# Projecting values only after the tokens have been weighted: an HGRN2 and differential attention layer on eight Trainium2 cores, rebuilt in head-wise units

## The chip, the cores and the metric

The kernel runs on all eight cores of one Trainium2 chip (trn2). The time is device microseconds of the slowest core. A core has TensorE (PE, matrix products; PEld is its weight load), VectorE (DVE), ScalarE (ACT), GpSimd (POOL) and SyncE (SP, which here only issues DMAs); the engines run their own instruction streams in order and wait for one another by semaphores. The cores don't exchange data: each owns 64 of the 512 latent tokens and computes whatever it needs of the others itself.

## What is computed

One layer of a diffusion backbone, width 2048, over 512 latent and 256 context tokens. The input projection has 8192 columns: for the recurrence q, two forget gates (forward, backward), i and g, for attention q, k and v, 1024 columns each.

```python
h = rmsnorm(x, norm1_g) * (1.0 + sc1) + sh1          # sc1, sh1 and four more from c_act @ w_ada
parts = jnp.split(h @ w_in, IN_SPLITS, axis=-1)      # q, f_fwd, f_bwd, i, g | q, k, v
# recurrence, 8 heads of 128, both directions, v_t is the part "i":
#   S_t = diag(f_t) S_{t-1} + k_t v_t^T, o_t = S_t^T q_t, k = 1 - f, f = lb + (1 - lb) sigmoid(z)
# attention, 8 heads, with 2-D rotary positions:
p1 = softmax(q1 @ k1.T * scale); p2 = softmax(q2 @ k2.T * scale)
o = (p1 - lam * p2) @ v
x = x + g1 * (jnp.concatenate([hg_lat, da_lat], -1) @ w_out)
x = x + g2 * peer(rmsnorm(x, norm2_g) * (1.0 + sc2) + sh2, w_query, sub_keys, u, v)
y = rmsnorm(x, final_norm_g)
```

`peer` picks 16 of 16384 experts for each of 8 query heads and token, and gathers their rows of two tables.

## The kernel before

The program is four blocks with a full wait between them.

**`modulation_and_input_projection`.** An *opening* streams 32 units of w_ada (1 MB each) and four units of w_in through a ring of six buffers, in the order of the list `OPENING`: eight modulation units, one projection unit, four times. TensorE multiplies a modulation unit (L631), turns the sum (L597), VectorE makes scale and shift of a quarter of the features and scales the tokens (L525 to L540), and TensorE runs a quarter of the first projection units once that quarter's low part `h_lo` is there. SyncE waits at L333 until a modulation unit has been read and at L335 until a projection unit has been split, before it overwrites the buffer.

Then come *heavy units*: 40 of 1 MB, four for each of the ten groups

```python
HEAVY = [(part, g) for part in ("f_maj", "f_min", "i", "k", "v") for g in range(2)]
```

A unit is four k-tiles of 128 rows by 512 columns. ScalarE copies its high part (L423), VectorE subtracts that for the low part (L548), and TensorE makes three products, high by high, high by low and low by high (L141 to L143, over the 512 latent tokens; L147 to L149, over 256 context tokens; `f_min` runs over 512 tokens in all and has none of the latter; L158 to L160 for i and v, with the tokens stationary). All 768 tokens are projected; ScalarE stores the results to HBM and later stages read them back. Every group is one of 512 columns, that is, of four heads.

Between heavy units stand 48 *light units* of half a megabyte, the columns of q, g and the attention's q for the core's own 64 tokens. They are loaded on ScalarE's own DMA queue (L449), split there and on GpSimd (L446, L386), and multiplied (L654, L655). The rest of w_ada (64 MB) is needed as sums over rows: SyncE loads it and VectorE multiplies and adds, 128x512 at a time (L571, L574).

**`key_value_projection_and_states`** runs the heavy units of k and v and, beside them, the gates, logs and scans of one head after the other (ScalarE, VectorE, GpSimd), turns the decayed keys on TensorE (L962) and multiplies them with the part i to the states (L972). It goes on with w_ada in half megabytes (L725 loads, L897 sums, two buffers).

**`mixers`** has no weights to project: levels of the recurrence inside the own tokens (L1301), rotated keys (L1282), attention scores (L1288, L1289), turned weights (L1354) and their product with v (L1322).

**`output_and_experts`** multiplies with w_out (L1563) and the query weights, both through a ring of twelve 1 MB buffers that is filled during the mixers, picks experts, gathers 64 + 64 times 64 rows per half (L1492) and sums them on VectorE (L1709, L1744).

## Time and profile before

| | |
|---|---|
| median of 3 runs | 1533.19 us (1533.06 to 1536.84) |
| the profiled execution | 1542.22 us |
| its slowest core, first to last instruction | 1540.7 us |
| the other cores | 1513.1 to 1534.9 us |
| TensorE busy | 994.2 us, 65% |
| VectorE busy | 836.0 us, 54% |
| ScalarE, GpSimd busy | 320.6 us, 473.3 us |
| moved by DMA | 389.47 MB, mean 253 GB/s |

A share over the whole span hides that the stages have different limits. So the profile is read by stretches: 0 to 188 us opening, 188 to 595 the heavy units with lights, 595 to 936 those of k and v with the states, 936 to 1028 mixers, from 1028 us on output and experts. A clock of 1 in the profile is 2.4 GHz. A matmul in full 32-bit floats shows as two records.

### The profile page before, as it was taken

To read this page: it belongs to the slowest core of one execution; us is meant where nothing else is said; L and a number is where in the kernel's file an instruction comes from. 1 tells how busy PE (TensorE), PEld (TensorE's weight loads), DVE (VectorE), ACT (ScalarE), POOL (GpSimd) and SP (SyncE) were. 2 spreads that over 40 slices of the span, in tenths; PEclk is the share of its full clock that TensorE was granted. 3 is DMA by queue.
4 is the path that set the end of the run, shared out by engine and by line. 5 is a ranking of instruction groups with operands and counts; after the bars stand their busy time and mean duration, and the time that the engine had idled before them with its cause. 6 is when DMAs were issued, how large, how long until landed. Compare 5 with 4: busy or idle time off the path is not lost. (4 is left out here: it accounts for less than half of the span.)

```text
span 1540.7 us, 14433 instructions; the slowest of 8 cores (1513.1 to 1540.7 us)
## 1 busy us (share of the span) xinstructions
PE 994.2 (65%) x4666; PEld 743.0 (48%) x4666; DVE 836.0 (54%) x997; ACT 320.6 (21%) x426; POOL 473.3 (31%) x278
## 2 busy tenths in 40 slices
PE   1577689989999999799989998897810000000005
PEld 0155578768788778578868886662300000000001
DVE  3222354366654414656634423713259988677776
ACT  4211222333322325234321202321100000000001
POOL 0000023333332333121200002700227768777730
PEclk9688888988889899899999998988965555555555
DMA  9777676587776643566554645589999999999994
GB/s 277 272 248 252 199 253 238 168 298 277 265 251 227 259 159 113 199 193 214 183 190 165 227 170 172 182 282 336 333 315 345 335 339 341 338 340 337 340 331 153
DMA packets 91578, 389.47 MB, mean 253 GB/s; under 512 B 9616, under 2 KB 28880, under 8 KB 56112
## 3 DMA queue, kind: packets, MB, share of 16 engines
q1 hardware_dynamic: 54000, 211.82, 41.3%
q0 software_dynamic: 18432, 134.23, 25.6%
q10 hardware_dynamic: 19072, 42.51, 8.1%
q8 instruction: 38, 0.62, 0.2%
q14 instruction: 36, 0.29, 0.1%
HBM read 369.61 MB, written 18.92 MB: 252 GB/s over the span
## 5 line engine op out<-in xcount | busy, mean ns | idle before, releaser
L386 POOL TENSOR_TENSOR light_parts<-arena,light_parts 128x1024 fp32r<-128x1024 f32 x48 | 124.2, 2588 | 457.1 <-ACT light_parts L446 457.1
L1612 PE MATMUL p_rows<-x_own,twice_identity 64*64 64x512 f32 x8 | 7.8, 1081 | 355.9 <-DVE h L1744 355.9
L141 PE MATMUL p_proj_bank<-h_hi,win_hi 128*128 128x512 f32 x384 | 165.9, 432 | 31.6 <-DVE win_lo L548 30.8
L1612 PEld LDWEIGHTS p_rows<-x_own,twice_identity 64*64 64x64 f32 x8 | 1.1, 203 | 361.4 <-issue 361.4
L1492 POOL DMA_INDIRECT ring<-in_u,expert x64 | 117.1, 1830 | 173.7 <-PE p_rows L1563 102.6
L1709 DVE SCALAR_TENSOR_TENSOR mod_scale<-ring,h 128x2048 f32<-128x2048 f32 x64 | 146.7, 2292 | 39.5 <-DMA ring<-in_u,expert 34.3
L142 PE MATMUL p_proj_bank<-h_lo,win_hi 128*128 128x512 f32 x384 | 160.9, 419 | 0.0
L1492 POOL DMA_INDIRECT ring<-in_v,expert x64 | 143.9, 2249 | 53.0 <-DVE mod_gate L1744 19.5
L143 PE MATMUL p_proj_bank<-h_hi,win_lo 128*128 128x512 f32 x384 | 159.8, 416 | 0.0
L158 PE MATMUL p_proj_bank<-win_hi,h_hi 128*128 128x512 f32 x384 | 157.5, 410 | 0.0
L159 PE MATMUL p_proj_bank<-win_hi,h_lo 128*128 128x512 f32 x384 | 156.0, 406 | 0.0
L160 PE MATMUL p_proj_bank<-win_lo,h_hi 128*128 128x512 f32 x384 | 156.0, 406 | 0.0
L574 DVE SCALAR_TENSOR_TENSOR arena<-arena,c_act 128x512 f32<-128x512 f32 x135 | 142.3, 1054 | 17.8 <-DMA arena<-in_w_ada 5.0
L897 DVE SCALAR_TENSOR_TENSOR mod_acc<-mod_half,c_act,mod_acc 128x512 f32<-128x512 f32 x105 | 84.7, 806 | 59.2 <-DMA mod_half<-in_w_ada 51.3
L548 DVE TENSOR_TENSOR win_lo<-win_stage,win_hi 128x2048 fp32r<-128x2048 f32 x21 | 48.1, 2288 | 107.1 <-ACT win_hi L423 107.1
L141 PEld LDWEIGHTS p_proj_bank<-h_hi,win_hi 128*128 128x128 f32 x384 | 79.3, 207 | 55.2 <-issue 49.2
L1744 DVE SCALAR_TENSOR_TENSOR h<-ring,expert_weight,h 128x2048 f32<-128x2048 f32 x36 | 84.6, 2351 | 22.7 <-DMA ring<-in_v,expert 21.9
L158 PEld LDWEIGHTS p_proj_bank<-win_hi,h_hi 128*128 128x128 f32 x384 | 76.6, 199 | 22.8 <-issue 7.4
L143 PEld LDWEIGHTS p_proj_bank<-h_hi,win_lo 128*128 128x128 f32 x384 | 78.9, 206 | 17.9
L446 ACT ACTIVATE light_parts<-arena 128x1024 fp32r<-128x1024 f32 x48 | 50.9, 1059 | 163.2 <-PE p_mod_row L655 153.9
L160 PEld LDWEIGHTS p_proj_bank<-win_lo,h_hi 128*128 128x128 f32 x384 | 76.6, 199 | 16.1
L159 PEld LDWEIGHTS p_proj_bank<-win_hi,h_lo 128*128 128x128 f32 x384 | 76.6, 200 | 15.5
(264 smaller groups left out, 1720.2 us busy)
## 6 DMA issues: line engine op xcount, KB each, us to landing
arena<-in_w_ada SPq DMA_DIRECT2D x46, 1024.0 KB, 7.4
win_stage<-in_w_in SPq DMA_DIRECT2D x36, 1024.0 KB, 9.2
mod_half<-in_w_ada SPq DMA_DIRECT2D x56, 512.0 KB, 4.7
arena<-in_w_in ACTq DMA_DIRECT2D x48, 512.0 KB, 5.8
ring<-in_w_out SPq DMA_DIRECT2D x16, 1024.0 KB, 13.4
ring<-in_w_query SPq DMA_DIRECT2D x16, 1024.0 KB, 31.5
win_stage<-in_w_ada SPq DMA_DIRECT2D x12, 1024.0 KB, 14.7
opening_stage<-in_w_ada SPq DMA_DIRECT2D x10, 1024.0 KB, 14.5
```

The costliest lines, as they stand in the source:

```text
L141: mm(dst, hi[:, w], tok(k.h_hi), start=first, stop=False)
L142: mm(dst, hi[:, w], tok(k.h_lo), start=False, stop=False)
L143: last = mm(dst, lo[:, w], tok(k.h_hi), start=False, stop=final)
L158: mm(bank[c][:], k.h_hi[:, kt, tok], hi[:, w], start=kt == 0, stop=False)
L159: mm(bank[c][:], k.h_lo[:, kt, tok], hi[:, w], start=False, stop=False)
L160: last = mm(bank[c][:], k.h_hi[:, kt, tok], lo[:, w], start=False, stop=kt == KT - 1)
L386: nc.gpsimd.tensor_tensor(l_lo, light[:, l % LIGHT_STAGES], l_hi.bitcast(F32), ALU.subtract).then_inc(z["l_lo"], 1)
L574: v.scalar_tensor_tensor(sofar, w, c, sofar, ALU.mult, ALU.add).then_inc(z["acc"], 1)
L897: v.scalar_tensor_tensor(acc[:], w, c, acc[:], ALU.mult, ALU.add).then_inc(z["acc"], 1)
L1492: nc.gpsimd.indirect_dma_start(ring[row_place(n)][:], None, dram[table], bass.IndirectOffsetOnAxis(expert[:, pick:pick + 1], 0)).then_inc( ...
L1709: v.scalar_tensor_tensor(products[:], ring[row_place(pick)][:], 1.0, h2[:], ALU.mult, ALU.mult, accum_out=pre[:, pick:pick + 1]).then_inc( ...
L1744: v.scalar_tensor_tensor(acc[:], row[:], w, acc[:], ALU.mult, ALU.add).then_inc(z["y"], 1)
```

## The change

The sums over tokens that i and v enter, the recurrence's and the attention's, are linear in the values, and a value is a token times a weight matrix. The changed kernel makes, for every head, the weights that its 64 own tokens give to all 768 tokens, sums the token matrix itself with these weights, and multiplies the sum with the value columns of that head. So i and v are never projected for all tokens, no gate or key is stored to HBM, and there are no states. Five blocks take the place of four:

- **`opening`**: the ring of w_ada has five buffers of its own, and units 0 and 1 run in quarter steps further back. GpSimd adds high and low part to whole tokens, TensorE turns them tile by tile (six transposes into one place, `p_scores`), and ScalarE copies and stores them ("ht"). Tiles 8 to 15 stand behind the last modulation unit.
- **`gates_and_weights`**: 64 steps. A *unit* is now one head's 128 columns with all 16 k-tiles, still 1 MB, and a step is a quarter of it (L119 to L121, L127 to L129). A unit's result stays in PSUM and goes straight into its head's gates and scans. At the sixth step of a head TensorE multiplies decayed keys and query to weights (L811), at the eighth of each second head it makes the levels (L822), whose exponents GpSimd prepares in 24 small subtractions. The light units are no longer split: two products of full floats in 64-wide strips (L786). They and the rest of w_ada, now in loads of 128x1024, are both loaded on SyncE's queue (L485, L163), two buffers each.
- **`keys_and_weights`**: six more units of keys in 24 steps, with rotation, scores, softmax and turned weights of a head between them, and 48 loads of w_ada in the pattern 3, 3, 3, 3, 2, 2, 0, 0.
- **`weighted_sums`**: turned tokens and weights are read back and split; 32 slots, each 18 products over a k-tile (L1221 to L1223), and after each second one 16 products with value weights in 64-wide strips (L1236).
- **`output_and_experts`** has the same work as before.

```diff
-HEAVY = [(part, g) for part in ("f_maj", "f_min", "i", "k", "v") for g in range(2)]
-LIGHT_STAGES = 3
...
+def load_unit(sp, k, dram, n):
+
+    if n >= RAWS:
+        sp.wait_ge(k.z["used"], n - RAWS + 1)
+    sp.dma_start(k.raw[n % RAWS][:], dram["w_head"][n]).then_inc(k.raw_in[n % RAWS], 16)
...
+    def load(self, sp, dram, z, st, st_in, bias, bias_in, i):
+        j, kt = divmod(i, KT)
...
+        if i >= len(st):
+            sp.wait_ge(z["acc"], 17 * ((i - len(st)) // KT) + (i - len(st)) % KT + 1)
+        sp.dma_start(st[i % len(st)][:], dram["w_ada2"][self.first + j, kt]).then_inc(st_in[i % len(st)], 16)
...
+STAGES = 5
+STEPS_AT = {8 * q + 13 + u: (q, u) for q in range(3) for u in range(2)}
+TURNS_AT = {8 * q + 20 + j: 4 * q + j for q in range(2) for j in range(4)}
...
+            def turn_tokens(t):
+
+                pe.wait_ge(z["whole"], t + 1)
+                if t:
+                    pe.wait_ge(z["turned"], t)
...
+                for n in range(TT):
+                    last = tr(S[:, n * P:(n + 1) * P], square[t % 2][:, n * P:(n + 1) * P], k.ident[:])
...
+LIGHT_STAGES = 2
+LIGHTS_AT = [2] * 4 + [1] * (8 * (LIGHT_GROUPS - 1))
+LIGHTS_AT += [0] * (GATE_STEPS - len(LIGHTS_AT))
+WIDE_GATES = Wide(0, 5, (2, 2, 2, 2, 2, 2, 1, 1, 1, 1, 0, 0))
...
+            def load_light(l):
+                if l >= LIGHT_STAGES:
+                    sp.wait_ge(z["l_used"], l - LIGHT_STAGES + 1)
...
+            for b in range(GATE_STEPS):
+                n, q = OPENING_UNITS + b // 4, b % 4
+                for l in lights_at(b + 1):
+                    load_light(l)
+                if q == 1:
+                    load_unit(sp, k, dram, n + 2)
+                load_wide(b + 1)
...
+            for b in range(GATE_STEPS):
+                h, o = divmod(b, 8)
+                quarter_of_unit(nc, pe, k, OPENING_UNITS + b // 4, b % 4)
+                for l in lights_at(b):
+                    light_unit(l)
...
+                if o == 5:
+                    far(h)
+                if o == 7 and h % 2:
+                    levels(h - 1)
+                    levels(h)
...
+WIDE_KEYS = Wide(WIDE_GATES.groups, 3, (3, 3, 3, 3, 2, 2, 0, 0))
...
+                for t in range(TT):
+                    if kt == 0:
+                        pe.wait_ge(z["s_lo"], TT * s + t + 1)
+                    turned = [ht[:, kt, j, t * P:(t + 1) * P] for j in range(2)]
+                    mm(Z[i % 2], turned[0], hi[s][:, :, t], start=t == 0, stop=False)
+                    mm(Z[i % 2], turned[0], lo[s][:, :, t], start=False, stop=False)
+                    last = mm(Z[i % 2], turned[1], hi[s][:, :, t], start=False, stop=t == TT - 1)
+                last.then_inc(z["done"], 1)
```

Three places in the engines' orders. First TensorE among the heavy units. Before, the order has k-tiles of six products (`win_hi`, `win_lo` are the parts of a unit) and two light k-tiles of two products each (`light_parts` against `h_own_parts`):

```order
L141 MATMUL p_proj_bank<-h_hi,win_hi 128x512
L142 MATMUL p_proj_bank<-h_lo,win_hi 128x512
L143 MATMUL p_proj_bank<-h_hi,win_lo 128x512
L147 MATMUL p_proj_bank<-h_hi,win_hi 128x256
L148 MATMUL p_proj_bank<-h_lo,win_hi 128x256
L149 MATMUL p_proj_bank<-h_hi,win_lo 128x256
L654 MATMUL p_mod_row<-light_parts,h_own_parts 128x512
L655 MATMUL p_mod_row<-light_parts,h_own_parts 128x512
```

Now, in a unit without context columns, near the sixth step of head 0 (`p_m` collects the lights, `p_t` turns their rows, `p_r` takes a head's weights):

```order
L119 MATMUL p_unit<-h_hi,unit_high 128x512
L120 MATMUL p_unit<-h_lo,unit_high 128x512
L121 MATMUL p_unit<-h_hi,unit_low_44 128x512
L786 MATMUL p_m<-light,h_own 64x512 x2
L811 MATMUL p_r<-query_decayed,decayed_maj 128x64
L811 MATMUL p_r<-query_decayed,decayed_min 128x64
L811 MATMUL p_r<-query_decayed,decayed_maj 128x64
L811 MATMUL p_r<-query_decayed,decayed_min 128x64
L811 MATMUL p_r<-query_decayed,decayed_maj 128x64 x3
```

A light is two products instead of four, and the recurrence of a head stands inside the units, in TensorE's queue, where a late operand holds all units behind it.

Second, SyncE's DMA queue in the same stretch. Before it alternates 1 MB of w_ada (into `arena`) with heavy units, and the lights stand on ScalarE's queue:

```order
L368 DMA arena<-in_w_ada 128x2048 x2
L276 DMA win_stage<-in_w_in 128x2048
L368 DMA arena<-in_w_ada 128x2048
L367 DMA mod_bias<-in_b_ada 1x512
L368 DMA arena<-in_w_ada 128x2048
```

Now lights, pairs of half-megabyte loads and units stand one behind the other:

```order
L485 DMA light<-in_w_light 128x1024
L163 DMA ada_0<-in_w_ada 128x1024
L163 DMA ada_1<-in_w_ada 128x1024
L485 DMA light<-in_w_light 128x1024
L85 DMA unit_raw<-in_w_head 128x2048
L163 DMA ada_0<-in_w_ada 128x1024
L163 DMA ada_1<-in_w_ada 128x1024
```

Each `light` waits for TensorE and each `ada` for VectorE, so the light of a step is issued only after the pair of the step before it.

Third, TensorE in the stretch of the mixers. Before, one head of attention and one level:

```order
L1288 MATMUL p_rows<-rope_key,query_blocks 128x512
L1289 MATMUL p_rows<-arena,query_blocks 128x256
L1282 MATMUL p_turned<-arena 128x512
L1322 MATMUL p_turned<-arena,da_value 128x64 x6
L1301 MATMUL p_turned<-arena 64x64 x8
L1354 MATMUL p_turned<-weigh,exp 128x64 x6
```

Now, in the place just ahead of the output projection, the end of one slot of weighted sums (`high_recurrence`, `low_recurrence` are the weights' parts) and the value products of a pair of slots:

```order
L1221 MATMUL p_rows<-high_recurrence,turned_parts 128x512
L1222 MATMUL p_rows<-low_recurrence,turned_parts 128x512
L1223 MATMUL p_rows<-high_recurrence,turned_parts 128x512
L1236 MATMUL p_rows<-value_weights,weighted 64x128 x16
```

Scores and turned weights have moved ahead, in between the key units.

## Rows read from the trace of the kernel before

**Rows 1.** The page's first line.
```profile
span 1540.7 us, 14433 instructions; the slowest of 8 cores (1513.1 to 1540.7 us)
```

**Rows 2.** Busy us by stage: PE, PEld, DVE, ACT, POOL; clock, DMA share, GB/s.
```profile
0.00:188.00 188.00, 109.27 (x612) 65.71 (x612) 60.17 (x98) 48.61 (x67) 0.91 (x7) 0.85 0.77 252
...
300.00:430.00 130.00, 124.43 (x480) 98.41 (x479) 84.00 (x74) 41.07 (x41) 43.97 (x17) 0.86 0.83 287
...
595.00:936.00 341.00, 316.79 (x1598) 265.47 (x1598) 169.98 (x256) 101.80 (x146) 44.63 (x52) 0.93 0.57 185
936.00:1028.00 92.00, 75.10 (x452) 59.58 (x452) 49.04 (x84) 27.81 (x44) 42.46 (x43) 0.83 0.65 212
1028.00:1105.00 77.00, 63.12 (x255) 22.51 (x257) 23.42 (x58) 13.63 (x29) 0.04 (x1) 0.87 0.98 337
1105.00:1540.70 435.70, 38.00 (x102) 11.94 (x98) 331.75 (x327) 10.18 (x24) 261.02 (x128) 0.53 0.94 319
```

**Rows 3.** The same view, two stretches of the opening.
```profile
104.00:116.00 12.00, 3.71 (x17) 2.63 (x10) 8.79 (x14) 5.88 (x9) 0.00 (x0) 0.60 0.16 59
116.00:144.00 28.00, 26.09 (x169) 16.99 (x167) 4.67 (x11) 3.52 (x7) 0.00 (x0) 0.99 0.99 329
```

**Rows 4.** Timeline of the opening: start us, us, engine, line, operation, out and in.
```profile
85.28 0.40 PE L141 MATMUL p_proj_bank<-h_hi,win_hi 128*128 128x512 f32 x1
...
85.97 0.28 PE L147 MATMUL p_proj_bank<-h_hi,win_hi 128*128 128x256 f32 x1
...
86.32 0.40 PE L141 MATMUL p_proj_bank<-h_hi,win_hi 128*128 128x512 f32 x1
...
173.82 1.06 PE L631 MATMUL p_mod_row<-opening_stage,c_wide 128*32 128x512 f32 x8
...
182.87 3.26 DVE L540 SCALAR_TENSOR_TENSOR h_lo<-x_all,mod,h_hi 128x512 fp32r<-128x512 f32 x6
```

**Rows 5.** TensorE's timeline: states, scores, output product in 64-wide strips.
```profile
651.88 2.39 PE L972 MATMUL p_states<-arena 128*128 128x128 f32 x20
...
981.36 1.08 PE L1288 MATMUL p_rows<-rope_key,query_blocks 128*128 128x512 f32 x2
...
1091.70 7.09 PE L1563 MATMUL p_rows<-ring,mix 128*64 128x512 f32 x32
```

**Rows 6.** Timeline of one head's gates and keys: first, a middle and the last step.
```profile
598.25 1.74 ACT L805 ACTIVATE arena<-arena,lower_bound,one_minus_lb 128x768 f32<-128x768 f32 x2 [0.43 <-DVE one_minus_lb L937]
...
603.11 0.85 ACT L812 ACTIVATE arena<-arena 128x768 f32<-128x768 f32 x1
...
609.36 2.85 POOL L771 TENSOR_TENSOR arena<-arena 128x704 f32<-128x704 f32 x2 [5.00 <-ACT arena L820]
```

**Rows 7.** Groups by line and shape: count, busy us, mean ns of one.
```profile
L764 POOL TENSOR_SCALAR key_own<-arena 128x64 f32<-128x64 f32 x16 | 8.8, 548 | 0.0
L1094 POOL TENSOR_TENSOR arena<-cum_own 128x256 f32<-128x256 f32 x6 | 5.6, 937 | 0.0
L897 DVE SCALAR_TENSOR_TENSOR mod_acc<-mod_half,c_act,mod_acc 128x512 f32<-128x512 f32 x105 | 84.7, 806 | 59.2 <-DMA mod_half<-in_w_ada 51.3
L1709 DVE SCALAR_TENSOR_TENSOR mod_scale<-ring,h 128x2048 f32<-128x2048 f32 x64 | 146.7, 2292 | 39.5 <-DMA ring<-in_u,expert 34.3
```

**Rows 8.** DMA issues: queue, count, KB each, median us to landing.
```profile
mod_half<-in_w_ada SPq DMA_DIRECT2D x56, 512.0 KB, 4.7
arena<-in_w_in ACTq DMA_DIRECT2D x48, 512.0 KB, 5.8
```

**Rows 9.** TensorE's timeline at two block boundaries; in brackets the idle time before.
```profile
938.83 1.57 PE L1282 MATMUL p_turned<-arena 128*128 128x512 f32 x2 [3.00 <-PEq L1781]
...
1028.27 3.50 PE L1563 MATMUL p_rows<-ring,mix 128*64 128x512 f32 x8 [2.27 <-PEq L1010]
```

**Rows 10.** Busy time of two stretches in which TensorE never paused; columns as in rows 2.
```profile
424.00:440.00 16.00, 15.87 (x61) 12.88 (x60) 8.85 (x8) 5.24 (x5) 5.18 (x2) 0.81 0.93 341
800.00:840.00 40.00, 40.00 (x184) 32.50 (x183) 17.96 (x21) 5.76 (x6) 0.00 (x0) 0.98 0.49 164
```

1753 lines of the change are left out of this document (823 added, 930 removed).

## The prediction

> **What bounds the kernel now.** I read the page, then busy time by stage, then TensorE's timeline. The profiled execution took 1542.22 us, its slowest core spans 1540.7 [rows 1]; the median of three runs, 1533.19, lies 9.0 lower. All sums are made on the profiled execution, and their difference is taken off the median.
>
> By stage [rows 2]: from 300 to 430 and from 595 to 936 us TensorE is 96 and 93% busy while the DMA engines are at 0.83 and 0.57. There the projection is bound by TensorE, at a granted clock of 0.86 and 0.93, between the two levels of 1.2 and 2.4 GHz. The first 188 us are another matter: TensorE works 58% of them. Inside them [rows 3] the transfers stand nearly still from 104 to 116 us, one of three such places, and run at 329 GB/s behind it: the modulation ring is full, TensorE's queue waits for VectorE's scaling of a quarter of the tokens, and nothing is released. From 1028 us on, the DMA engines are at 0.98 and 0.94 to the end: output projection, queries and row gathers. The change leaves that stage's work alone, and the ring of w_out is full at its start either way. So I predict the stretch from 0 to the last matmul of the mixers at 1026 us (the row that follows it is at 1028.27 [rows 9]), and carry the rest over.
>
> **What is removed.** 16 of the 40 projection units (i and v, 384 full products of three) go, and so do the high and low parts of 48 light units, key transposes, states and the separate 92 us of mixers, in which TensorE is busy 75 [rows 2]. **What is added** is 192 products of three, small matmuls, and a second pass over the tokens through HBM. One k-tile of a unit with context takes 1.04 us at full clock, its three 512-column matmuls 0.69 of it [rows 4].
>
> *Stage A, opening.* About 49 MB: 33.5 of modulation weights (32 loads), 6.3 of tokens, 3.1 of units, 6.3 of turned tokens stored, half of those after the last modulation unit. The steps on a quarter of the tokens now stand two modulation units later, which is 6 us of transfers against stalls of 12, so I take the stalls as gone and the rate as 325 GB/s [rows 3]: 46/0.325 = 141, with the start 146 us for the last modulation unit, which ended at 174.9 before [rows 4]. Behind it come a scaling chain (11 us: before, the last h_lo ended at 186.1 [rows 4]) and eight of the sixteen turned tiles. They share one PSUM place, so they go one by one: 12 records of 0.12 us (20 take 2.39 [rows 5]) at a clock of 0.87, a copy of 128x768 (0.85 [rows 6]) and two handovers, 3 us each, 24. A last store and the two steps left add 9. A = 190.
>
> *Stage B, gates, 64 steps.* Nine units with context, 9 x 16 x 1.04 = 150, and seven without, 7 x 16 x 0.69 = 77, together 226. Lights: the nearest row is the output product in 64-wide strips, 32 records in 7.09 [rows 5], 0.44 us a matmul, 96 of them: 42. Everything small on TensorE (20 records a head of decayed queries, 14 of levels, folds, sums) at 0.12 us a record: 42. Sum 311 at full clock; at 0.87, 357. To that come 6 for the first loads, 10 for the last head's tail, 10 for waits of the per-head chain, and the pace of VectorE's modulation products, which is the uncertain term.
>
> That pace: a half megabyte landed in 4.7 us (its queue lightly loaded) or 5.8 [rows 8]; I take 5.2. A product of 128x1024 lies between 0.81 (128x512) and 2.29 (128x2048) [rows 7], by width 1.3. Two buffers and a load issued only when a product is done make one turn of two loads 5.2 + 1.3 + 0.3 = 6.8 us, plus 0.1 for a handover, where TensorE's mean step is 5.6 (357 us for 64 steps). In six steps of a group of twelve with two loads each VectorE falls 6 x 1.3 = 8 us behind. A light is issued from the same SyncE queue behind those loads, so it is late once the lag passes some 7 us: two steps, 11.2, less landing 5.8 and 0.9 of matmuls are 4.5, and some 2.5 of lead at the start. The four steps with one load and the two with none make the lag good. 1 us by five groups: 5. B = 388.
>
> What costs nothing here: the split of heavy units on ScalarE and VectorE (2.3 us on VectorE for 128x2048 [rows 7], of a unit of 13 to 19), under TensorE's units; if VectorE were late with it, each unit would wait.
>
> *Stage C, keys.* Six units 99.6; rotations, scores and turned weights at 3.6 us a head (512 columns with 128 stationary: 0.54 a record at that clock [rows 5]), 29; sums 6. That is 135, at 0.9 150. But 48 loads of half a megabyte at two in flight go at 6.8/2 = 3.4 each: 163, three products to a step of some 5 us, and the split of the next unit stands behind them on VectorE. So the loads set the end: 163 + 6 for the start + 15 for the last heads' softmax = 184.
>
> *Stage D, weighted sums.* 192 x 3 x 0.23 = 132.5, 256 value matmuls of 64x128 between 0.11 (a quarter of 0.44) and 0.24 (two records of 0.12): 0.144, nearer to the strips, 37; folds 5. 174.5 at 0.93 is 188; 8 for the first loads and splits and 3 for the tail. D = 199. Reloads (two in flight, 3.3 us each) lie beneath slots of 4.5 to 5.5 us.
>
> *Boundaries.* Three block ends inside the stretch, each with an emptied pipeline at 3.0 or 2.27 us [rows 9]: 8.
>
> Sum 190 + 388 + 184 + 199 + 8 = 969 against 1026: 57 less, 1485 on the profile's execution and 1476 on the median.
>
> **The bounds.** Landing 4.7 instead of 5.2 gives back 17 (B 5, C 12), 5.8 costs 32 (B 18, C 14); value matmuls at either end are -9 and +26; the small records at half their price -24; per-head waits at 0, -10. The forecast's own range is 1440 to 1512.
>
> **The rivals.**
>
> *No waits to speak of* (R1). TensorE was granted 0.98 in a stretch in which it was fully busy and the DMA engines at half [rows 10]. If the loads keep ahead and the clock is 0.95: A 185, B 311/0.95 + 13 = 340, C 150, D 190, with 8 it is 873, so 1380. Against it stands that every load waits for a product. Chance 0.13, its range 1380 to 1445.
>
> *The wide loads set the pace* (R2, the other side). Place: SyncE's queue, where load_light and load_wide stand behind each other's waits. Price: each us that a load lands later costs 30 us in B (six steps, five groups) and 24 in C. From 5.2 us the gain of 57 is gone at 6.3 us. At 6.8 it is 86 more, 1562: slower. For it speaks that 5.8 [rows 8] has been seen already, with the DMA engines at no more than 0.83 [rows 2]; against it that the half-megabyte loads beside the states, issued in the very same way, took 4.7. Chance 0.15.
>
> *The chain of a head holds TensorE* (R3). From gates to decayed keys it passes ScalarE, VectorE, ScalarE and GpSimd, and with the split of a unit and two products between; to the multiplication that ends it at 612.2 before [rows 6] it took 14 from the gates at 598.3, and by the steps added (two sigmoids, a table load, two products) I put it at 20; 24 small subtractions on GpSimd follow for each pair of heads. At 0.55 us (128x64 [rows 7]) they take 13, and with exponential and operands (7) the levels are ready at about 40 us, just as the last step of the pair ends (four steps of 5.8 and four of 4.2, 40). At 0.94 (128x256) they take 9.4 longer, and with VectorE 2.6 late that is 12 for each of four pairs: 48, so 1524. Chance 0.10.
>
> *The low dense clock throughout* (R4). From 424 to 440 us TensorE was granted 0.81 while it was 99% busy [rows 10]. At that in B, C and D: 311/0.81 = 384, 27 more; 135/0.81 = 167, 4 more; 174.5/0.81 = 215, 27 more: 58, so 1534, no change. 
>
> That the change does not do what it says I give no chance: the removed matmuls are gone from TensorE's order.
>
> **How the numbers follow.** A measurement of this kernel tells about 0.3%, 4.6 us, from no change. Chances: forecast 0.57, R1 0.13, R2 0.15, R3 0.10, R4 0.05. Faster is below 1528.6: 0.54 of the forecast, R1 whole, 0.05 of R3, 0.72 in all. Within 4.6: 0.01 of the forecast, 0.03 of R3, 0.02 of R4 and 0.01 of R2, 0.07. Slower: the rest, 0.21. The range of 8 in 10 runs from 1400, leaving out the lower third of R1 (0.05), to 1555, leaving out the larger part of R2 and the tails of R3 and R4 (0.13).
>
> **What the profile would show.** The last modulation unit at about 146 us with transfers near 0.95 and no standstill before it; eight copies of turned tiles 3 us apart behind it. In B TensorE some 92% busy, its waits put down to light loads, and VectorE's to ada loads of 5 to 6 us. In C VectorE waiting for the loads and TensorE for the low split, busy 80%. In D TensorE over 93% busy. From the first w_out matmul to the end 512 us as before. The forecast is wrong if the landing of half a megabyte is under 4.5 or over 6.3, if levels or decayed queries head TensorE's waits, or if turned tiles take 5 us each.

## The result

The change makes the kernel slower. The median of five runs is 1559.86 us (1556.19 to 1585.98) against 1533.19 us for the kernel before, measured beside it: a ratio of 1.0175, with an interval of 1.0129 to 1.0220. Ratios, here and below, leave out runs in which one die was granted a lower clock than the other, as in the one of 1585.98 us. The profiled execution took 1556.19 us. That is only 14 us more than the profiled execution of the kernel before, which lay 9 over its median. The engines' busy time on its slowest core, whose span is 1554.8 us (1540.7 in [rows 1]):

```profile
PE 896.4 (58%) x4506; PEld 614.5 (40%) x4506; DVE 756.5 (49%) x935; ACT 296.2 (19%) x455; POOL 401.7 (26%) x317
```

TensorE works 98 us less than before (994.2), and VectorE 79 less (836.0). The work went, and the time grew: what came is waiting. Where, the stages tell. The columns are those of [rows 2]; the cuts are TensorE's last and first matmul at each block boundary (two of the three short rows between blocks are left out):

```profile
0.00:186.00 186.00, 107.24 (x564) 58.79 (x564) 57.59 (x96) 55.70 (x79) 34.06 (x23) 0.79 0.80 263
186.00:207.20 21.20, 0.00 (x0) 0.02 (x1) 2.64 (x3) 4.82 (x7) 2.55 (x4) 0.57 0.61 169
207.20:629.60 422.40, 357.95 (x1732) 255.96 (x1732) 215.16 (x312) 136.75 (x201) 82.00 (x144) 0.90 0.60 199
...
640.80:852.70 211.90, 158.35 (x734) 123.95 (x734) 99.13 (x106) 29.51 (x47) 27.25 (x17) 0.83 0.47 153
...
864.30:1042.70 178.40, 172.72 (x1122) 141.31 (x1122) 22.69 (x28) 39.19 (x62) 0.00 (x0) 0.98 0.56 198
1042.70:1554.80 512.10, 100.11 (x354) 34.45 (x354) 355.14 (x385) 23.67 (x53) 254.92 (x128) 0.58 0.95 320
```

The output stage takes 512.1 us; before, from 1028.27 [rows 9] to 1540.7 [rows 1], 512.4. So all that happened lies ahead of it: 1042.7 us where the forecast had 969, and the kernel before 1026. Held against the forecast's stages, with the boundary and the first loads of a stage apart:

| stretch | forecast | measured | difference |
|---|---|---|---|
| A, opening | 190 | 185.6 | -4 |
| start of the gates (2.7 + 6) | 8.7 | 21.7 | +13 |
| B, gates (388 less the start's 6) | 382 | 422.4 | +40 |
| start of the keys | 8.7 | 11.2 | +3 |
| C, keys (184 less 6) | 178 | 211.9 | +34 |
| start of the weighted sums (2.7 + 8) | 10.7 | 11.6 | +1 |
| D, weighted sums (199 less 8) | 191 | 178.4 | -13 |
| sum | 969 | 1042.7 | +74 |

TensorE's busy time is near what was forecast: 358 in B (357), 158 in C (150). The rest is waits, 39 of the 40 us in B and 26 of the 34 in C. TensorE's waits from 186 to 860 us, by instruction and releaser: us in total, times, the longest:

```profile
PE p_m L786 <- DMA light<-in_w_light: 39.8, 18, 6.8
PE p_t L1052 <- DVE weigh L993: 38.4, 5, 14.5
PE p_unit L119 <- ACT kept_head L574: 21.7, 1, 21.7
PE p_r L811 <- DVE query_decayed L713: 13.8, 2, 13.0
PE p_r L1061 <- DMA twice_identity<-in_twice_identity: 11.3, 1, 11.3
PE p_t L801 <- DVE mod_acc L180: 10.7, 4, 6.2
PE p_scores L1044 <- POOL rope_key L914: 9.2, 4, 3.1
...
```

In B the lights stand first, 39.8; the levels (L822) have no row at all. The two single waits, 21.7 and 11.3, are the starts of the gates and of the keys. In C it is `weigh`, VectorE's scaling of the softmax weights. The next view, VectorE's waits in the keys stage from 640 to 853 us, shows what VectorE itself stands for:

```profile
DVE mod_acc_b L176 <- DMA ada_0b<-in_w_ada: 28.0, 17, 3.4
DVE mod_acc_b L176 <- DMA ada_1b<-in_w_ada: 23.7, 16, 5.9
DVE rope_tmp L977 <- PE p_r L1038: 20.8, 4, 8.8
DVE unit_low L99 <- ACT unit_high L93: 20.4, 3, 11.0
...
```

One place shows how it goes. The timeline there (start us, us, engine, line, operation, out and in; idle time before it and its releaser in brackets):

```profile
677.05 1.28 DVE L176 SCALAR_TENSOR_TENSOR mod_acc_b<-ada_0b,c_act,mod_acc_b 128x1024 f32<-128x1024 f32 x1 [1.96 <-DMA ada_0b<-in_w_ada]
...
678.40 0.33 SPq L163 DMA_DIRECT2D ada_0b<-in_w_ada  x1
678.51 0.26 DVE L993 TENSOR_SCALAR weigh<-softmax_weights,exp_inv 128x64 f32<-128x64 f32 x1
678.91 2.79 PE L1052 MATMUL p_t<-weigh,exp 128*128 128x64 f32 x12 [14.47 <-DVE weigh L993]
...
683.70 0.69 DVE L977 TENSOR_TENSOR rope_tmp<-p_r,rope_sin 128x512 f32<-128x512 f32 x1 [4.93 <-PE p_r L1038]
684.31 1.27 DVE L176 SCALAR_TENSOR_TENSOR mod_acc_b<-ada_1b,c_act,mod_acc_b 128x1024 f32<-128x1024 f32 x1
685.65 0.33 SPq L163 DMA_DIRECT2D ada_1b<-in_w_ada  x1
685.69 2.13 DVE L176 SCALAR_TENSOR_TENSOR mod_acc_b<-ada_0b,c_act,mod_acc_b 128x1024 f32<-128x1024 f32 x1
```

`weigh` stands in VectorE's queue behind products that wait for their loads; TensorE stands 14.47 us for it. Then VectorE stands 4.93 for the rotation that TensorE can only make now. Both buffers have filled by then (the two products at 684.31 and 685.69 find theirs without a wait), and no further load could be issued from 678.40 to 685.65, until the first of them had been multiplied. So the two engines wait for one another in turn, and the loads wait behind both.

In B the same thing shows on SyncE's queue. The light of a step stands behind a load that is issued only when VectorE's product is done:

```profile
255.64 1.28 DVE L176 SCALAR_TENSOR_TENSOR mod_acc<-ada,c_act,mod_acc 128x1024 f32<-128x1024 f32 x1 [2.40 <-DMA ada<-in_w_ada]
...
257.00 0.33 SPq L163 DMA_DIRECT2D ada<-in_w_ada  x1
257.42 0.40 SPq L485 DMA_DIRECT2D light<-in_w_light  x1
...
262.29 1.98 PE L786 MATMUL p_m<-light,h_own 128*64 128x512 f32 x4 [4.82 <-DMA light<-in_w_light]
```

The product ends at 256.92, the load goes out at 257.00, the light behind it at 257.42, and TensorE, done at 257.5, stands 4.82 us. Over the whole of 186 to 860 us this sums up, on SyncE's queue and on VectorE, to

```profile
SPq L162 <- DVE mod_acc L176: 162.1, 63, 7.3
...
SPq L484 <- PE p_m L786: 90.4, 25, 13.2
```

```profile
DVE mod_acc L176 <- DMA ada<-in_w_ada: 101.6, 46, 7.2
```

SyncE stands 162 us for VectorE's products of the gates before it can issue a load, and 90 for TensorE's light products before it can issue a light. VectorE stands 102 us for these loads, so in the gates too it is late by waiting and not by too much work.

And the stall costs twice. Two stretches behind the one of 4.82 us, columns as in [rows 2]:

```profile
262.30:266.90 4.60, 4.60 (x10) 2.43 (x11) 0.00 (x0) 0.00 (x0) 0.00 (x0) 0.50 0.97 308
267.30:271.00 3.70, 3.70 (x16) 2.14 (x15) 2.45 (x2) 2.01 (x3) 0.00 (x0) 1.00 0.85 316
```

Right behind it TensorE is granted 0.50, the lower of the two clock levels, 1.2 GHz, and its matmuls of 512 columns follow each other every 0.43 us; from 267.3 on it is granted 1.00, 2.4 GHz, and they follow every 0.23.

The start of the gates block is a third place:

```profile
204.54 0.18 DVE L748 TENSOR_TENSOR gamma_diff<-hg_gamma 128x16 f32<-128x16 f32 x1 [13.16 <-DMA level_masks<-in_level_masks]
...
206.48 0.59 ACT L574 ACTIVATE kept_head<-p_unit 128x512 f32<-128x512 f32 x1
...
207.21 0.77 PE L119 MATMUL p_unit<-h_hi,unit_high 128*128 128x512 f32 x1 [21.66 <-ACT kept_head L574]
```

ScalarE takes the first unit out of PSUM (L574) only after the lower bound, the lower bound waits for constants, and these are loaded once the block has begun (the first at 191.7) and land at 204.5. TensorE's last matmul of the opening ended at 185.6.

The transfers themselves were not slow. DMA issues by queue, count, KB and median us to landing, against 4.7 and 5.8 in [rows 8]:

```profile
ada<-in_w_ada SPq DMA_DIRECT2D x80, 512.0 KB, 5.0
...
light<-in_w_light SPq DMA_DIRECT2D x48, 512.0 KB, 6.0
...
ada_0b<-in_w_ada SPq DMA_DIRECT2D x24, 512.0 KB, 4.0
```

### The profile page after: what moved, and what is told of

It reads as the page before. It is cut to its first block and busy times, and to the rows that moved or that the text cites. A ratio compares the mean times of both kernels' runs of the same rounds, so it can differ in the third digit from the quotient of the medians.

```text
span 1554.8 us, 13859 instructions; the slowest of 8 cores (1530.3 to 1554.8 us)
## 1 busy us (share of the span) xinstructions
PE 896.4 (58%) x4506; PEld 614.5 (40%) x4506; DVE 756.5 (49%) x935; ACT 296.2 (19%) x455; POOL 401.7 (26%) x317
## 5 line engine op out<-in xcount | busy, mean ns | idle before, releaser
L119 PE MATMUL p_unit<-h_hi,unit_high 128*128 128x512 f32 x384 | 176.9, 461 | 21.7 <-ACT kept_head L574 21.7
L120 PE MATMUL p_unit<-h_lo,unit_high 128*128 128x512 f32 x384 | 161.9, 422 | 0.0
L121 PE MATMUL p_unit<-h_hi,unit_low 128*128 128x512 f32 x384 | 160.9, 419 | 0.0
L176 DVE SCALAR_TENSOR_TENSOR mod_acc<-ada,c_act,mod_acc 128x1024 f32<-128x1024 f32 x75 | 101.8, 1357 | 103.0 <-DMA ada<-in_w_ada 101.6
L119 PEld LDWEIGHTS p_unit<-h_hi,unit_high 128*128 128x128 f32 x384 | 80.9, 211 | 85.2 <-issue 70.1
L120 PEld LDWEIGHTS p_unit<-h_lo,unit_high 128*128 128x128 f32 x384 | 80.5, 210 | 17.5 <-issue 2.8
L121 PEld LDWEIGHTS p_unit<-h_hi,unit_low 128*128 128x128 f32 x384 | 79.3, 207 | 19.4
L786 PE MATMUL p_m<-light,h_own 128*64 128x512 f32 x192 | 57.8, 683 | 39.9 <-DMA light<-in_w_light 39.8
L128 PE MATMUL p_unit_context<-h_lo,unit_high 128*128 128x256 f32 x256 | 72.4, 283 | 0.0
L129 PE MATMUL p_unit_context<-h_hi,unit_low 128*128 128x256 f32 x256 | 72.3, 282 | 0.0
L127 PE MATMUL p_unit_context<-h_hi,unit_high 128*128 128x256 f32 x256 | 72.2, 282 | 0.0
```

The lines of the kernel that those rows point to most:

```text
L119: mm(dst, hi[:, w], tok(k.h_hi, kt), start=kt == 0, stop=False)
L120: mm(dst, hi[:, w], tok(k.h_lo, kt), start=False, stop=False)
L121: last = mm(dst, lo[:, w], tok(k.h_hi, kt), start=False, stop=kt == KT - 1)
L127: mm(ctx, hi[:, w], k.h_hi[:, kt, SEQ:TOK], start=kt == 0, stop=False)
L128: mm(ctx, hi[:, w], k.h_lo[:, kt, SEQ:TOK], start=False, stop=False)
L129: last = mm(ctx, lo[:, w], k.h_hi[:, kt, SEQ:TOK], start=False, stop=kt == KT - 1)
```

## The experiments

The question is what makes the 74 us: the loads of w_ada with their turns through VectorE and SyncE, or something that only stands beside them (the softmax's place in VectorE's queue, the pattern of loads, the lights' buffers, the block starts). Four sets were run on four chips; each ratio is to the kernel before on the same chip, with its 95% interval. The changed kernel itself was not run on these four. Kernels that left its stages as long as they were came out at 1.008 to 1.013 there, so a ratio is not held against its 1.0175 more closely than that:

| kernel | median us | ratio to before |
|---|---|---|
| k_softmax_first | 1549.34 | 1.0134 (1.0072 to 1.0196) |
| k_wide3 | 1522.99 | 0.9926 (0.9898 to 0.9954) |
| g_even | 1546.89 | 1.0083 (1.0055 to 1.0111) |
| bounds | 1545.97 | 1.0097 (1.0063 to 1.0131) |
| g_wide3 | 1534.62 | 1.0052 (1.0028 to 1.0075) |
| g_light3 | 1552.02 | 1.0134 (1.0075 to 1.0193) |
| k_wide3_first | 1516.76 | 0.9939 (0.9911 to 0.9967) |
| gk_wide3 | 1500.99 | 0.9822 (0.9781 to 0.9863) |
| k_even | 1553.06 | 1.0076 (1.0035 to 1.0117) |
| gk_spread | 1487.45 | 0.9640 (0.9527 to 0.9753) |
| gk_bounds | 1500.43 | 0.9704 (0.9589 to 0.9819) |
| gk_all | 1486.01 | 0.9621 (0.9531 to 0.9711) |
| noload | 1456.76 | 0.9532 (0.9475 to 0.9590) |
| nolight | 1535.98 | 0.9997 (0.9975 to 1.0019) |

The stages say more than the totals. This table is worked out from the traces, one profiled execution each, as the median over the eight cores, in us: A to the last turned tile, B from there to the last level (start included), C to the last turned weights (start included), D the weighted sums, and the start of the output projection.

| kernel | A | B | C | D | output starts |
|---|---|---|---|---|---|
| after | 185.6 | 432.8 | 222.4 | 179.1 | 1036.3 |
| k_softmax_first | 184.1 | 435.2 | 221.6 | 179.1 | 1032.5 |
| k_even | 185.4 | 439.5 | 226.9 | 179.2 | 1042.6 |
| k_wide3 | 183.0 | 434.4 | 191.2 | 179.5 | 1002.0 |
| k_wide3_first | 183.9 | 439.2 | 187.5 | 179.3 | 1004.0 |
| g_even | 183.7 | 432.1 | 221.4 | 180.1 | 1031.2 |
| g_light3 | 183.2 | 438.7 | 220.9 | 179.0 | 1036.6 |
| g_wide3 | 183.6 | 424.0 | 221.8 | 179.8 | 1022.8 |
| bounds | 183.7 | 432.3 | 220.9 | 179.0 | 1029.9 |
| gk_wide3 | 183.1 | 415.9 | 187.3 | 178.6 | 979.9 |
| gk_bounds | 183.8 | 420.2 | 187.5 | 179.6 | 984.5 |
| gk_spread | 184.1 | 403.8 | 188.1 | 179.2 | 970.2 |
| gk_all | 185.0 | 397.2 | 190.7 | 182.2 | 968.2 |
| noload | 186.9 | 376.0 | 177.8 | 178.9 | 933.9 |
| nolight | 185.7 | 411.4 | 222.6 | 179.9 | 1013.0 |

Stages that an experiment leaves alone vary too: A and D by some 4 us, B by 7 among the kernels that change only the keys. Smaller differences are not read as effects.

### The keys stage

**k_softmax_first.** VectorE makes a head's softmax weights ahead of a step's products, not behind them.

```diff
+                if b - 1 in ROTATED_AT:
+                    weights(ROTATED_AT[b - 1])
                 if b in ROTATED_AT:
...
-                if b - 1 in ROTATED_AT:
-                    weights(ROTATED_AT[b - 1])
```

> In the key stage of the changed kernel TensorE waits 38 us for VectorE's weigh (L993), which stands in VectorE's queue behind the three modulation products of its step, and these wait for their loads. Here VectorE takes the weights of a head ahead of the products of the same step; nothing else is changed. Theory 1, order: the wait falls from 38 to under 8 us, the stage from 212 to about 180, the time by 25 to 32 us to about 1529. Theory 2, the loads themselves set the pace of the stage (48 loads at two in flight): the wait only moves, to the sums of the modulation or to the low split, the stage stays over 205 us, and the time within 6 us of the changed kernel.

C is 221.6 where it was 222.4. TensorE's waits (186 to 860 us, columns as above):

```profile
PE p_t L1052 <- DVE weigh L993: 24.2, 5, 7.3
...
PE p_scores L1044 <- POOL rope_key L914: 17.6, 6, 6.7
```

Those for `weigh` fell from 38.4 to 24.2, those for rotated keys rose from 9.2 to 17.6: the longest wait of the stage was shortened, and the stage was not.

**k_even.** The 48 loads are spread 2, 2, 2, 2, 3, 3, 2, 0 over the steps of a group, so that no early step has three.

```diff
-WIDE_KEYS = Wide(WIDE_GATES.groups, 3, (3, 3, 3, 3, 2, 2, 0, 0))
+WIDE_KEYS = Wide(WIDE_GATES.groups, 3, (2, 2, 2, 2, 3, 3, 2, 0))
```

> The changed kernel with two buffers everywhere; only the pattern of the key stage's loads over the eight steps of a group is 2, 2, 2, 2, 3, 3, 2, 0 in place of 3, 3, 3, 3, 2, 2, 0, 0, the same 48 loads. Theory 1, a step with more products than buffers pays a whole turn of a load (issue, landing of some 4, product 1.3) in VectorE's queue, where the split of a unit and the softmax stand behind it: two threes in place of four, so the stage falls by 3 groups times two turns of some 3 to 5 us, from 222 to 200 or 205, and TensorE's wait for weigh from 38 to some 20. Theory 2, what counts is the 48 loads in a chain: the stage stays within 5 us of 222.

C is 226.9, no shorter. TensorE's waits from 200 to 860 us in this kernel, columns as above:

```profile
PE p_m L1058 <- DVE mod_acc_b L180: 31.3, 3, 13.0
...
PE p_t L1052 <- DVE weigh L993: 16.0, 5, 4.2
```

The waits for `weigh` more than halved (16.0), and the sums that close a group (L1058, 3.4 in the changed kernel) took the same time on themselves. With two buffers, neither the order in a step nor the pattern over the steps matters: the 48 products took 177 us from first to last, as before (178).

**k_wide3.** A third buffer for these loads; the room comes from a small tile that now lies in the rotation's scratch.

```diff
-        st, acc, bias, mrow = [sb(f"ada2_{s}b", [P, WIDE]) for s in range(2)], sb("mod2_acc_b", [P, WIDE]), sb("mod2_bias_b", [1, WIDE]), sb("mod2_row_b", [1, 512])
+        st, acc, bias, mrow = [sb(f"ada2_{s}b", [P, WIDE]) for s in range(3)], sb("mod2_acc_b", [P, WIDE]), sb("mod2_bias_b", [1, WIDE]), sb("mod2_row_b", [1, 512])
...
+        lamp = rtmp[:, 0:128].rearrange("p (a n) -> p a n", n=64)
...
+            dve.wait_ge(z["qblk"], 1)
             v.tensor_tensor(lamp[:], lamv[:, 0:2], lamv[:, 2:4], ALU.mult).then_inc(z["ready"], 1)
```

> The other half of the same question: the order stays, but the modulation loads of the key stage have three buffers instead of two (a small product shares another tile to make room). Theory 1, order: VectorE's own wait for loads, 52 us in that stage, falls by a third to a half, and the wait for weigh falls with it only in part, to some 20 us; 8 to 15 us less in all. Theory 2, the loads set the pace: the stage falls with the turn of a load, from 212 to about 180, 30 us less. If neither the number of buffers nor the order matters, what holds the stage is the bandwidth, and the landing of a load rises from 4.0 towards 6 us.

C is 191.2, 31 us less, and this alone brings the kernel to 0.9926 of before. VectorE's waits in its keys stage (636 to 825 us):

```profile
DVE mod_acc_b L176 <- DMA ada_1b<-in_w_ada: 6.3, 6, 2.3
DVE mod_acc_b L176 <- DMA ada_0b<-in_w_ada: 5.7, 7, 1.6
...
DVE mod_acc_b L176 <- DMA ada_2b<-in_w_ada: 4.1, 6, 1.3
```

16 us instead of 52, with the same loads from the same queue, although their median landing rose to between 4.6 and 4.9 us. While VectorE does other work or waits for TensorE, a third load is on its way.

**k_wide3_first** puts both together.

```diff
-        st, acc, bias, mrow = [sb(f"ada2_{s}b", [P, WIDE]) for s in range(2)], sb("mod2_acc_b", [P, WIDE]), sb("mod2_bias_b", [1, WIDE]), sb("mod2_row_b", [1, 512])
+        st, acc, bias, mrow = [sb(f"ada2_{s}b", [P, WIDE]) for s in range(3)], sb("mod2_acc_b", [P, WIDE]), sb("mod2_bias_b", [1, WIDE]), sb("mod2_row_b", [1, 512])
...
+                if b - 1 in ROTATED_AT:
+                    weights(ROTATED_AT[b - 1])
```

> In the key stage both edits: three buffers for the modulation loads and a head's softmax weights ahead of the products of their step. The third buffer alone took the stage from 222 to 191 us on the median core, the order alone changed it by less than 1. Theory 1, with the exposed landing gone the order counts, since weigh then stands only behind products: TensorE's wait for weigh falls from 21 to under 8 us, the stage to about 178, 10 to 14 us less than with the third buffer alone. Theory 2, weigh is then late for another reason (the exponential on ScalarE, the maxima): no change beyond 4 us against the third buffer alone.

C is 187.5, 4 less than with the buffer alone, which is no more than such stages vary; 0.9939 against 0.9926 says the same.

### The gates stage

**g_even.** The loads of a group stand 2, 1, 2, 1, ... instead of six pairs, four single ones and two empty steps.

```diff
-WIDE_GATES = Wide(0, 5, (2, 2, 2, 2, 2, 2, 1, 1, 1, 1, 0, 0))
+WIDE_GATES = Wide(0, 5, (2, 1, 2, 1, 2, 1, 2, 1, 2, 2, 0, 0))
```

> Only the pattern of modulation loads over the twelve steps of a group in the gate stage: 2, 1, 2, 1, 2, 1, 2, 1, 2, 2, 0, 0 in place of six twos, four ones and two noughts; the number of loads and products is the same. Theory 1, the light loads are late because they stand in SyncE's queue behind waits for VectorE's products, which fall behind by some us in every step with two loads: the wait for lights falls from 40 us to under 20, the stage from 422 to about 400, the time by 15 to 25 us. Theory 2, the DMA engines are short of bandwidth in this stage: the same bytes in the same time, the wait stays at 35 or more, no change beyond 5 us.

B is 432.1 (432.8): nothing, and the ratio's interval, 1.0055 to 1.0111, lies just below that of the changed kernel on another chip.

**g_light3.** A third buffer for the lights, loaded a step earlier; a one-row tile is shared for the room.

```diff
-LIGHT_STAGES = 2
+LIGHT_STAGES = 3
...
-            for l in lights_at(0):
+            for l in range(LIGHT_STAGES):
                 load_light(l)
...
-                    load_light(l)
+                    if l + LIGHT_STAGES - 2 < 8 * LIGHT_GROUPS:
+                        load_light(l + LIGHT_STAGES - 2)
```

> The gate stage with three buffers for the light loads instead of two, each light loaded one light earlier; two buffers for the modulation as in the changed kernel (the same shared tile as in the run with three). Theory 1, the turn of the modulation loads sets the pace of SyncE's queue: the wait for lights falls to under 20, but the queue goes no faster, so waits of TensorE for sums and for decayed queries rise from 24 to 40 us or more, and the stage falls by less than 15 us of 432. Theory 2, the lights' own two buffers: the wait for lights falls to under 10, nothing takes its place, and the stage falls by 30 us or more.

B is 438.7. The waits were moved, not removed; TensorE's waits from 200 to 860 us:

```profile
PE p_m L795 <- DMA light<-in_w_light: 27.9, 15, 6.2
...
PE p_t L810 <- DVE mod_acc L180: 18.3, 4, 6.5
...
PE p_r L820 <- DVE query_decayed L722: 16.8, 3, 13.6
```

Lights 28 (40), but sums and decayed queries together 35 (24). The lights head the list only because they stand behind the w_ada loads in SyncE's queue; freed of that, TensorE meets VectorE, which is late for the same reason.

**nolight.** Only the first two light loads are made; the lights' products run on these two tiles. It leaves out the loading of 46 of the 48 units of own tokens.

```diff
                 if l >= LIGHT_STAGES:
-                    sp.wait_ge(z["l_used"], l - LIGHT_STAGES + 1)
+                    return
```

> The changed kernel, but only the first two of the 48 light loads are made and all light products use them, so that the own tokens' projections are left out; 24 MB are not moved. Theory 1, the modulation loads set the pace of the gate stage and the lights only show it: TensorE's 40 us of waiting for lights move to sums and decayed queries, and the stage falls by less than 15 of 432 us. Theory 2, the lights' own loads cost the 40 us: the stage falls by 35 or more. Between the two, what 0.5 MB less in each of 44 steps is worth as bandwidth.

B is 411.4: 21 less, half of the lights' 40. The median landing of `ada` fell from 5.0 to 4.4, and TensorE waits elsewhere (200 to 860 us):

```profile
PE p_r L811 <- DVE query_decayed L713: 30.2, 4, 14.5
```

The decayed queries cost 30 where they cost 13.8: VectorE is still late. So the lights' own loads are worth something between the two theories: half of their wait is gained, the other half moves.

**noload.** After the first two buffers no load of this part of w_ada is made, in both stages; the products remain, on those tiles. It leaves out 78 of 80 loads in B and 46 of 48 in C.

```diff
         if i >= len(st):
-            sp.wait_ge(z["acc"], 17 * ((i - len(st)) // KT) + (i - len(st)) % KT + 1)
+            return
...
-        dve.wait_ge(st_in[i % len(st)], 16 * (i // len(st)) + 16)
+        dve.wait_ge(st_in[i % len(st)], 16)
```

> The changed kernel with its two buffers, but of the modulation loads in the gate and key stages only the first two of each are made; all products are computed, on those two tiles over and over, so most of the modulation is left out and 62 MB are not moved. What remains of the waits has nothing to do with these loads. Theory 1, the turn of the loads makes the whole excess: the gate stage falls from 432 to about 395 from the end of the opening (the 22 us of its start stay), the key stage from 222 to about 170, some 90 us in all. Theory 2, VectorE's own queue (products, splits, scans, softmax in program order) makes most of it: less than 40 us are won, and TensorE still waits for weigh and for sums.

B loses 57 and C 45; the output starts 102 us earlier. That is the whole excess of 74 and 28 more. It is the price of the loads in every way, turns and bandwidth together. The gates, columns as in [rows 2] (the second row holds the block's end, up to 568.3, and the start of the keys):

```profile
206.00:563.00 357.00, 329.66 (x1684) 238.19 (x1685) 222.53 (x313) 139.14 (x205) 88.24 (x144) 0.96 0.37 124
563.00:575.00 12.00, 5.27 (x50) 4.63 (x48) 3.02 (x4) 0.70 (x1) 0.83 (x1) 0.83 0.09 34
```

In the gates TensorE's clock is 0.96 instead of 0.90. The 1732 records that took 358 us take 330 + 5 = 335 here (two stand in both rows). So of the 57 us some 23 are matmuls that run slower, and the rest, 34, are stalls. That they run slower because of the stalls, and not because of the transfers, is borne out by gk_all below: it moves the same bytes in less time, with fewer stalls, at 0.93.

**g_wide3.** A third buffer for the loads in B (a one-row tile is shared for the room).

```diff
-        st, acc, bias, mrow = [sb(f"ada2_{s}", [P, WIDE]) for s in range(2)], sb("mod2_acc", [P, WIDE]), sb("mod2_bias", [1, WIDE]), sb("mod2_row", [1, 512])
+        st, acc, bias, mrow = [sb(f"ada2_{s}", [P, WIDE]) for s in range(3)], sb("mod2_acc", [P, WIDE]), sb("mod2_bias", [1, WIDE]), row[0:1]
...
+                if rows_sent[0]:
+                    act.wait_ge(z["mod_stored"], 16 * rows_sent[0])
                 a(row[:], M[:], ACT.Copy).then_inc(z["row"], 1)
```

> The gate stage with three buffers for the modulation loads instead of two; the row of a sum shares the tile of the own tokens' rows to make room, and is taken ahead of them. In the changed kernel the stage takes 432 us from the end of the opening on the median core, TensorE waits 40 to 44 us for lights in it and VectorE 102 us for its loads; an even pattern of the loads left all of that as it was. Theory 1, the turn of a load (issue, landing 5.0, product 1.3) with two in flight sets the pace, and lights are late because SyncE stands in waits for it: VectorE's wait falls from 102 to under 50, the lights' from 40 to under 20, the stage from 432 to about 400, the time by 25 to 35 us. Theory 2, lights are late by their own two buffers and their landing of 6.0 us: VectorE's wait falls, the lights' stays over 30, and the time falls by less than 10 us. Theory 3, bandwidth: landings grow from 5.0 to 6 us or more and nothing is won.

B is 424.0, 9 less, little more than B varies; the same edit gave 31 in the keys. (The shared tile costs something too: TensorE waits 5.1 us, in two waits that were not there before, until ScalarE has copied the own tokens' rows.) The difference is in the DMA issues of this kernel:

```profile
ada<-in_w_ada SPq DMA_DIRECT2D x80, 512.0 KB, 6.4
```

A load now takes 6.4 us to land, not 5.0. In a step with two loads, a light and a quarter of a unit, 1.84 MB have to come in 5.6 us, the forecast's step, which would be 328 GB/s (an estimate); the opening reached 329 with the DMA engines at 0.99 [rows 3]. So it may be bandwidth that more loads in flight run into in the pairs' steps. If so, an even pattern, which was worth nothing with two buffers, should be worth something with three. gk_spread asks that.

### Both stages

**gk_wide3** joins g_wide3 and k_wide3_first.

```diff
-        st, acc, bias, mrow = [sb(f"ada2_{s}", [P, WIDE]) for s in range(2)], sb("mod2_acc", [P, WIDE]), sb("mod2_bias", [1, WIDE]), sb("mod2_row", [1, 512])
+        st, acc, bias, mrow = [sb(f"ada2_{s}", [P, WIDE]) for s in range(3)], sb("mod2_acc", [P, WIDE]), sb("mod2_bias", [1, WIDE]), row[0:1]
...
-        st, acc, bias, mrow = [sb(f"ada2_{s}b", [P, WIDE]) for s in range(2)], sb("mod2_acc_b", [P, WIDE]), sb("mod2_bias_b", [1, WIDE]), sb("mod2_row_b", [1, 512])
+        st, acc, bias, mrow = [sb(f"ada2_{s}b", [P, WIDE]) for s in range(3)], sb("mod2_acc_b", [P, WIDE]), sb("mod2_bias_b", [1, WIDE]), sb("mod2_row_b", [1, 512])
```

> All of it: three modulation buffers in the gate stage and in the key stage, and the softmax weights first. If the gains stand apart (different stretches, one engine's queue each), the time is that of the run with both edits in the key stage less the gain of the gate stage alone: some 1480 to 1490 us if the gate stage gives 30, about 1510 if it gives nothing. A loss against the sum of more than 5 us would say that what is won in the gate stage is lost at the start of the next.

B 415.9, C 187.3, ratio 0.9822: the gains of both parts, added (the softmax's order, which is in it too, gave nothing that can be told from the noise). Two more buffers of half a megabyte each turn the slower kernel into a faster one.

**gk_spread** adds the even pattern, and takes every third step free of a light.

```diff
-LIGHTS_AT = [2] * 4 + [1] * (8 * (LIGHT_GROUPS - 1))
+LIGHTS_AT = [2] * 4 + [1, 1, 0] * (4 * (LIGHT_GROUPS - 1))
...
-WIDE_GATES = Wide(0, 5, (2, 2, 2, 2, 2, 2, 1, 1, 1, 1, 0, 0))
+WIDE_GATES = Wide(0, 5, (2, 1, 2, 1, 2, 1, 2, 1, 2, 2, 0, 0))
```

> On top of three buffers in both stages and the softmax first: the even pattern of modulation loads in the gate stage, and the last 40 lights over 60 steps (1, 1, 0) instead of 40. In a step with two modulation loads, a light and a quarter of a unit 1.84 MB are asked for in some 5.6 us, 328 GB/s, about what the DMA engines give at most here (335 to 340). Theory 1, what is left of the waits for lights, 29 us, and of VectorE's for its loads, 67 us, is bandwidth within these steps: landings fall from 6.4 and 6.9 back to under 5.5, the waits for lights to under 12, the stage from 416 to about 395. Theory 2, it is the turn of a load as before: landings stay, the stage falls by less than 8 us.

B is 403.8, 12 less than in gk_wide3, and the landing came back in part:

```profile
ada<-in_w_ada SPq DMA_DIRECT2D x80, 512.0 KB, 5.5
```

VectorE's waits for its loads in the gates, 101.6 us in the changed kernel, are 78.7 in g_wide3, 72.5 in gk_wide3 and 36.5 here. Which of the two edits did it, the loads' pattern or the lights', was not tested apart.

**bounds** takes away what the start of a block waits for: ScalarE takes unit 0 before it waits for the lower bound, and in the keys the first quarter of a unit goes ahead of the product that needs constants.

```diff
+            take_maj(0)
             act.wait_ge(z["lb"], 1)
             a(lb[:], gdiff[:], ACT.Sigmoid).then_inc(z["lb"], 1)
-            take_maj(0)
...
-            pe.wait_ge(z["const_in"], CONSTS)
-            mm(R[:], perm[:], flat(qa), start=True, stop=True).then_inc(z["rotq"], 1)
...
+                if b == 0:
+                    pe.wait_ge(z["const_in"], CONSTS)
+                    mm(R[:], perm[:], flat(qa), start=True, stop=True).then_inc(z["rotq"], 1)
```

> The starts of two stages alone. In the gate stage ScalarE takes the first unit out of PSUM before it waits for the lower bounds, in the key stage TensorE runs the first quarter of a unit before it waits for the constants of the rotation. Theory 1, the 21.7 and 11.3 us in which TensorE stands still there are waits for constants that are loaded only once the stage has begun: the first falls to about 10 and the second to 3 to 5, but the first light lands no earlier, so that some 10 to 15 us in all are won. Theory 2, it is the end of the stage before (stores that land) that holds TensorE: less than 5 us are won.

B is 432.3 and C 220.9, as without it, though the start itself is shorter. TensorE's waits for lights rise on every core, on the slowest from 39.8 to 53.3:

```profile
PE p_m L786 <- DMA light<-in_w_light: 53.3, 22, 6.7
```

With the loads setting the pace, TensorE starts earlier and waits later.

**gk_bounds** is gk_wide3 with that edit.

```diff
+            take_maj(0)
             act.wait_ge(z["lb"], 1)
```

> On top of three buffers in both stages and the softmax first: the first unit taken out of PSUM before the wait for the bounds, and the first quarter of a key unit ahead of the rotation's constants. In the changed kernel this gave nothing in the gate stage (432 us from the end of the opening with it and without), although TensorE began some 10 us earlier. Theory 1, the gate stage was paced by its loads, so an earlier start was waited away; with three buffers it counts in part: 5 to 10 us less there, and 5 to 8 at the key stage. Theory 2, the first light and the first head's chain set the start in any case: nothing again in the gate stage, and 5 at most in the key stage.

TensorE's waits ahead of the gates' first units:

```profile
PE p_unit L119 <- ACT kept_head L574: 8.5, 1, 8.5
...
PE p_unit L119 <- PEq L451: 5.9, 1, 5.9
```

14.4 us instead of 22.1 in gk_wide3, but B is 420.2 against 415.9 there. Even here the eight us are waited away further on. Whether they would be gained once the loads keep ahead is open: the next kernel has B 7 lower than gk_spread, which is as much as B varies.

**gk_all** has all the edits.

```diff
+LIGHTS_AT = [2] * 4 + [1, 1, 0] * (4 * (LIGHT_GROUPS - 1))
...
+WIDE_GATES = Wide(0, 5, (2, 1, 2, 1, 2, 1, 2, 1, 2, 2, 0, 0))
...
+            take_maj(0)
             act.wait_ge(z["lb"], 1)
```

> Three buffers, softmax first, spread loads and earlier starts together. If the parts add: the gain of the run with spread loads and that of the run with earlier starts, so some 1470 us, 3.5% under the kernel before. If the spread loads already make the starts wait for nothing else, or the other way round, it stays within 4 us of the better of the two.

It is the fastest that computes everything, 1486.01 us, 0.9621 of before (gk_spread, 0.9640, can't be told from it). The gates of its slowest core, start included:

```profile
185.00:582.00 397.00, 343.36 (x1712) 246.08 (x1713) 221.97 (x312) 136.84 (x202) 95.67 (x148) 0.93 0.65 221
```

B with its start is 397, where the forecast has 391 (382 + 8.7), and C 191, where it has 187 (178 + 8.7). Once the loads nearly keep up, the stages come out near the forecast's, and its time of 1476 lies 10 us below this one. That is in part luck: in the gates TensorE works 343 us where 357 were put, and stands 54 where 34 were put.

## Why the prediction was wrong

It forecast 1476, faster; the kernel takes 1560, slower, 5 us above the end of its range.

**The step that failed** is "the pace of VectorE's modulation products", put at 5 us in B and, in C, at 48 loads of 3.4. It made the turn of two loads from landing, product and handover, 6.8 us, and took VectorE as free whenever a load lands. In C the products run from 650.5 to 828.1 us, 3.7 each, although landings were shorter than assumed, 4.0 and 4.4 instead of 5.2. With 4.2 the forecast's own formula gives (4.2 + 1.3 + 0.3) / 2 = 2.9, or 139 us for 48; 178 were needed. The 39 us between are turns that waited while VectorE did something else in its order: splits that wait for ScalarE (20.4), rotations that wait for TensorE (20.8), and reductions and scalings besides. How the 39 divide among these was not taken apart. With two buffers, such a us can stop the next issue, and k_wide3 shows that it does: a third buffer, 31 us less. By luck the landing that was put too high hid 24 of the 39 (163 for 139). So of the 34 us by which C was over its forecast only 15 lie in this term; 10 more are the tail, some 25 from the last product to the last turned weights where 15 were put (as much in noload), and 10 pass before the first product. In B noload puts the loads' price at 57, not 5: without them B and its start take 376, where the forecast without its 5 has 386.

**The rivals.** R2 named the place, SyncE's queue with lights behind loads, and the sign; that its 1562 is so near is luck, for its lever was wrong: it made landing time the lever, with 6.3 us as the point of decision, and landing was 5.0 in B and 4.2 in C. By its own test it would have been ruled out. What decides is how long a buffer stays taken, of which landing is only a part; g_wide3 and gk_spread, with landings of 6.4 and 5.5, have shorter gates than the changed kernel with 5.0. R1, no waits, is nearly what noload shows when the loads are gone: the gates at 0.96, 1456.76 in all, 12 above R1's range. R3 was wrong in this kernel: decayed queries cost 13.8 in two waits, and levels none. R4 was wrong too: the gates ran at 0.90, the keys at 0.83 and the weighted sums, with TensorE 97% busy, at 0.98.
**Point by point.** The opening came out at 185.6 (190): the last modulation unit ended at 150.9, not 146, and the eight turned tiles behind it took 22 us, where 24 were put. The start of the gates was mis-sized, 21.7 instead of 8.7: the forecast asked which loads come first and not which constants ScalarE needs before it empties PSUM. But bounds shows that this term had no price of its own here. The gates' matmuls were right in time, 358 for 357, by luck: the clock was 0.90 where 0.87 was put, so the work was more, some 322 us at full clock where 311 were put. D was 13 below: it ran at 0.98 where 0.93 was put. The output stage was right, 512.1 for 512.4.

**What stays open.** gk_all's gates, 397, still stand 21 above noload's 376. How much of that is bandwidth and how much VectorE's order was not taken apart.
